# A one-core decoder block: raw first tiles, channel sums in column groups, last weight slabs in pieces

## The chip, the core and the metric

The program runs on one core of a Trainium2 chip. The metric is the time of one execution in microseconds (us) on the device. TensorE (PE in the rows) multiplies matrices into eight PSUM banks, VectorE (DVE) and ScalarE (ACT) work element by element, GpSimd (POOL) prepares constants, and SyncE (SP) issues most of the DMA transfers. Each engine runs its own instructions in order and waits for the others by semaphores.

## The reference

One decoder layer for 256 tokens of width 1024, all in float32:

```python
h = rms_norm(x, g_mix)                       # x * rsqrt(mean(x^2) + eps) * gain
proj = h @ w_in                              # 1024 x 9232: q, k, v, z, beta/a (16 columns), qd, kd, vd, 2 gates
qkv = silu(causal_depthwise_conv(proj[q, k, v], conv_w))
q = l2_normalize(q) * 128 ** -0.5;  k = l2_normalize(k)       # per head of 128 channels
beta = sigmoid(beta_in);  g = -exp(a_log) * softplus(a_in + dt_bias)
oa = rms_norm(gated_delta_rule(q, k, v, beta, g)) * silu(z)
od = rms_norm(diff_attention(qd, kd, vd, lam, rel_bias))
x = x + (sigmoid(gate_a) * oa + sigmoid(gate_b) * od) @ w_o
h2 = rms_norm(x, g_ffn)
top_w, top_i = softmax(top4(h2 @ w_router + b_router))        # 4 of 32 experts per token
x = x + sum over chosen e of top_w * (swiglu(h2 @ w_up[e] + b_up[e]) @ w_down[e] + b_down[e])
```

## The kernel before

**Front.** SyncE loads x in two transfers of 128 rows, then w_in in 18 pieces of 512 columns (2 MB each, three places in a ring in SBUF, L433). ScalarE sums the squares of x (L583), VectorE and ScalarE take the inverse root (L820 to L825), VectorE scales the rows of x (L831), TensorE turns them (L1235), and VectorE multiplies by the gain while it writes hT, the normalised x with channels on partitions (L837). TensorE opens with 20 products that nobody reads (L1228).

**Tiles.** The channels of k, q and v are 24 tiles of 128 channels (L1274): 8 products a tile, weights as the stationary operand, hT with all 256 tokens moving. Tile t waits for the piece that holds it and until tile t-2 has been taken out of its PSUM bank (ScalarE, L639). VectorE applies the convolution (L860, L862), ScalarE the tanh (L609), VectorE the SiLU product (L870), ScalarE squares it (L615), and TensorE sums the squares over the channels four tiles later: `nsum`, two products whose stationary operand is the block of squares and whose moving operand is one column of ones (L1294). A list `sched` sets the order that all engines follow: after which tile the item `ba` stands (16 columns of w_in for beta and a: hT stationary, 16 moving columns, L1301), `gc` (the running sum of the decays, L1307), `gr` (turns, L1313), `E` (decay matrices on VectorE and ScalarE, L929, L664), `nr` (inverse roots). After the tiles come 24 projections with tokens on partitions (`pj`, L1284), between whose halves the delta rule and the attention are woven in, then w_o (L1418) and the router.

**Experts.** The weights of the 32 experts are 192 slabs of 2 MB, four of w_up (two rows of 2048 columns per partition) and two of w_down per expert, in a ring of 11 places. SyncE (L389) issues a slab when its place is free: the first 11 as places of the front die, the others when TensorE has used the slab before. Per expert TensorE does the bias (L1535), 32 up products in pairs on the two column halves of the array (L1544), the gather of the next expert's tokens (L1491) and their turn (L1498), the turn of the gates (L1559), the combination of the expert before (L1504), the turn of the activations (L1566) and 16 down products in pairs (L1581). The loop body holds two experts, `half` 0 and 1. The output goes out in four stores (L467 on SyncE, L805 on ScalarE).

## Time and profile before

| | |
|---|---|
| median of 3 runs | 1284.97 us (1281.85 to 1285.1) |
| the profiled execution | 1285.55 us, of which the span is 1283.8 us |
| TensorE busy | 1236.9 us (96%) |
| VectorE, ScalarE, GpSimd busy | 368.4, 286.0, 42.6 us |
| HBM read | 449.21 MB, 351 GB/s over the span |
| of the profiled execution, outside the span | 1.75 us (1285.55 - 1283.8) |

The span is what the trace covers; the execution's time is a little longer. A share is an average over stages: the front moves some 70 MB in 377 us, the expert loop some 380 MB in 885 us. In the rows a product of float32 operands shows as two records of TensorE, a turn (transpose) as one.

### The profile page before, as it was taken

To read this page: it belongs to the slowest core of one execution; us is meant where nothing else is said; L and a number is where in the kernel's file an instruction comes from. 1 tells how busy PE (TensorE), PEld (TensorE's weight loads), DVE (VectorE), ACT (ScalarE), POOL (GpSimd) and SP (SyncE) were. 2 spreads that over 40 slices of the span, in tenths; PEclk is the share of its full clock that TensorE was granted. 3 is DMA by queue.
4 is the path that set the end of the run, shared out by engine and by line. 5 is a ranking of instruction groups with operands and counts; after the bars stand their busy time and mean duration, and the time that the engine had idled before them with its cause. 6 is when DMAs were issued, how large, how long until landed. Compare 5 with 4: busy or idle time off the path is not lost.

```text
span 1283.8 us, 14575 instructions
## 1 busy us (share of the span) xinstructions
PE 1236.9 (96%) x5600; PEld 554.0 (43%) x5600; DVE 368.4 (29%) x1060; ACT 286.0 (22%) x564; POOL 42.6 (3%) x98
## 2 busy tenths in 40 slices
PE   8999999999999999999999999999999999999987
PEld 7887466654443333333333333333333333333332
DVE  4666815665341221111211112211111112111111
ACT  3331122252122121122211122211112211211112
POOL 3400010101000000000000000000000000000000
PEclk8999999999999999999999999999999999999999
DMA  7733541376669999999999999999999999999996
GB/s 239 204 132 94 193 135 71 136 290 248 251 254 426 429 428 429 428 429 428 429 428 428 428 429 427 430 427 428 429 428 429 428 429 428 429 428 429 427 430 267
DMA packets 57292, 451.93 MB, mean 352 GB/s; under 512 B 10456, under 2 KB 10584, under 8 KB 32560
## 3 DMA queue, kind: packets, MB, share of 16 engines
q1 hardware_dynamic: 53552, 447.24, 84.0%
q0 software_dynamic: 1120, 3.56, 1.2%
q10 hardware_dynamic: 2592, 0.79, 0.3%
q8 instruction: 14, 0.23, 0.1%
q14 instruction: 14, 0.11, 0.0%
HBM read 449.21 MB, written 1.97 MB: 351 GB/s over the span
## 4 chain that ended last, share of the span: by engine, by line
PE 67%; DMA 26%; DVE 3%; ACT 2%; SPq 1%; issue 1%; ACTq 0%; DVEq 0%
DMA ring<-in_w_up_dram 23%; PE pb L1544 20%; PE pb L1581 14%; PE pb L1284 11%; PE pb L1274 6%; PE pb L1504 4%; PE pb L1491 2%; PE pb L1418 2%; PE pb L1260 2%; DMA ring<-in_w_down_dram 2%; PE pb L1498 1%; SPq L389 1%; PE pb L1566 1%; DMA ring<-in_w_in_dram 1%; ACT buf_b L798 1%
## 5 line engine op out<-in xcount | busy, mean ns | idle before, releaser
L1544 PE MATMUL pb<-ring,buf_a 128*64 128x512 f32 x2048 | 461.6, 595 | 27.1 <-DMA ring<-in_w_up_dram 26.9
L1544 PEld LDWEIGHTS pb<-ring,buf_a 128*64 128x64 f32 x2048 | 147.9, 137 | 295.9 <-issue 274.1
L1581 PE MATMUL pb<-ring,buf_b 128*64 128x512 f32 x1024 | 227.0, 595 | 8.0 <-ACT buf_b L798 7.1
L1207 DVE TENSOR_SCALAR buf_a<-pb 128x256 f32<-128x256 f32 x64 | 26.9, 421 | 712.9 <-PE pb L1544 712.9
L1284 PE MATMUL pb<-ring 128*128 128x512 f32 x384 | 171.4, 594 | 0.0
L1581 PEld LDWEIGHTS pb<-ring,buf_b 128*64 128x64 f32 x1024 | 70.4, 137 | 142.5 <-issue 123.3
L776 ACT ACT_TABLE_LOAD x32 | 41.1, 1283 | 302.4 <-PE pb L1491 302.4
L1284 PEld LDWEIGHTS pb<-ring 128*128 128x128 f32 x384 | 70.3, 190 | 76.1 <-issue 75.1
L1274 PE MATMUL pb<-ring 128*128 128x256 f32 x384 | 90.2, 390 | 1.0 <-ACT ring L639 0.6
L1274 PEld LDWEIGHTS pb<-ring 128*128 128x128 f32 x384 | 73.5, 195 | 11.1 <-ACT ring L639 0.7
L800 ACT COPY buf_b<-pb 128x512 f32<-128x512 f32 x32 | 18.7, 585 | 222.3 <-PE pb L1581 222.3
L1504 PE MATMUL pb<-buf_b 64*128 64x512 f32 x264 | 65.6, 615 | 0.8 <-ACT buf_b L800 0.8
L1491 PE MATMUL pb<-xt,plan 128*64 128x512 f32 x264 | 62.7, 592 | 0.8 <-DVE plan L1151 0.8
L792 ACT ACTIVATE buf_a<-buf_a 128x256 f32<-128x256 f32 x64 | 26.7, 417 | 155.0 <-DVE buf_a L1207 155.0
L792 ACT ACT_TABLE_LOAD x32 | 41.1, 1283 | 0.6
L862 DVE SCALAR_TENSOR_TENSOR ring<-ring,par 128x255 f32<-128x255 f32 (+2 forms) x72 | 36.1, 501 | 2.6
L1491 PEld LDWEIGHTS pb<-xt,plan 128*64 128x64 f32 x264 | 20.5, 137 | 36.3 <-issue 36.3
L1504 PEld LDWEIGHTS pb<-buf_b 64*128 64x128 f32 x264 | 22.8, 186 | 22.5 <-issue 22.5
L1260 PEld LDWEIGHTS pb<-ring 128*128 128x128 f32 x240 | 29.0, 192 | 6.2 <-issue 6.2
L1213 DVE SCALAR_TENSOR_TENSOR buf_b<-buf_a 128x256 f32<-128x256 f32 x64 | 27.2, 425 | 12.1 <-DVE buf_a L1210 8.2
L1210 DVE TENSOR_TENSOR buf_a<-buf_a 128x256 f32<-128x256 f32 x64 | 27.2, 425 | 9.7 <-ACT buf_a L792 5.9
L1260 PE MATMUL pb<-ring 128*128 128x128 f32 x240 | 29.2, 275 | 0.0
(286 smaller groups left out, 804.6 us busy)
## 6 DMA issues: line engine op xcount, KB each, us to landing
ring<-in_w_up_dram SPq DMA_DIRECT2D x128, 2048.0 KB, 29.7
ring<-in_w_down_dram SPq DMA_DIRECT2D x64, 2048.0 KB, 25.1
ring<-in_w_in_dram SPq DMA_DIRECT2D x18, 2048.0 KB, 7.8
ring<-in_w_o_dram SPq DMA_DIRECT2D x2, 2048.0 KB, 12.1
xt<-in_x_dram SPq DMA_DIRECT2D x2, 512.0 KB, 4.2
ring<-t_rows POOLq DMA_DIRECT2D x4, 256.0 KB, 5.1
ring<-in_b_gate_dram POOLq DMA_DIRECT2D x1, 1024.0 KB, 6.7
out_dram<-xt ACTq DMA_DIRECT2D x2, 256.0 KB, 2.9
```

What stands on the lines that cost most here:

```text
L776: sc.copy(xgt, pb[:, 3, :]).then_inc(s_xgt, 1)
L792: sc.activation(sgm[:, 256 * n_:256 * n_ + 256], glu[:, 256 * n_:256 * n_ + 256], ACT.Sigmoid, scale=ALPHA).then_inc(s_sgm, 1)
L862: ins = v.scalar_tensor_tensor(out=a[:, d:], in0=src[:, 0:T - d], scalar=conv_c[:, 3 - d, tap:tap + 1], in1=a[:, d:], op0=ALU.mult, op1=AL ...
L1210: v.tensor_tensor(sgm[:, cols], sgm[:, cols], glu[:, cols], ALU.mult).then_inc(s_mdve, 1)
L1213: v.scalar_tensor_tensor(out=act[:, cols], in0=lin[:, cols], scalar=1.0, in1=sgm[:, cols], op0=ALU.add, op1=ALU.mult).then_inc(s_actv, 1)
L1260: ins = mm(psA[:, h], lhs(h), rhs(h), start=True, stop=True)
L1274: ins = mm(pb[:, t % 2, 0:T], w[:, c, (t % 4) * P:(t % 4) * P + P], hT[:, c, :], start=(c == 0), stop=(c == KC - 1))
L1284: ins = mm(pb[:, q % 2, :], hT[:, c, b * P:(b + 1) * P], piece_at(n)[:, c, :], start=(c == 0), stop=(c == KC - 1))
L1491: ins = mm(pb[64 * n_:64 * n_ + 64, 3, :], sel[:, b, :], xt[:, b, 512 * n_:512 * n_ + 512], start=(b == 0), stop=(b == NB - 1), skip_group ...
L1504: return mm(pb[:, 4 + 2 * b + n_, :], GT[rows, b * P:(b + 1) * P], ys[rows, :], start=False, stop=True, skip_group_check=True)
L1544: ins = mm(pb[64 * hf:64 * hf + 64, n_, :], xg[:, c, :], slot(m)[:, at_:at_ + 512], start=False, stop=(c == KC - 1), skip_group_check=True)
L1581: ins = mm(pb[64 * hf:64 * hf + 64, 2, :], actT[:, j, hf_in, :], slot(m)[:, at_:at_ + 512], start=(c == 0), stop=(c == KC - 1), skip_group ...
```

## The change

**Start.** x comes in two halves of 512 channels for all tokens; between them SyncE loads the first tile's weights in two halves (256 KB each), then the second tile's (512 KB), the 16 columns of beta and a, and the rest of the first piece; the small parameters that ScalarE used to issue follow on SyncE's queue, g_mix goes to ScalarE's. TensorE opens with 10 products, turns x as it comes and VectorE multiplies by the gain (xT). Tiles 0 and 1 (`NRAW`) are computed from xT, without the inverse root of the rows. The root is turned into a row per token (`rr_rows`), and VectorE multiplies by it when it takes these tiles out of PSUM; hT is made from xT and `rr_rows` in two halves for tile 2 and later.

**Channel sums.** `nsum` and `ba` swap their operands: 8 or 16 stationary columns (for `nsum` a window of `pick`, which holds one column of ones among zeros) and 128 moving tokens, the two blocks of tokens in the column groups at partitions 0 and 64. The rows are copied by ScalarE and turned back by TensorE (`bt`, `nc`/`nt`). `ba`, `gc`, `gr`, `E` and `nr` stand one or two tiles later.

**Experts.** The last w_up slab is loaded in two halves by columns, the last w_down slab in three pieces, each with a semaphore. In `half` 1 of the loop, the gather and the turn of the next expert's tokens stand one slab earlier.

```diff
-    WARM = 20
+    WARM = 10
+    NRAW = 2
...
-    extra = {2: [("ba",)], 4: [("gc",)], 5: [("gr",)], 8: [("E",)], 12: [("nr", 0)], 19: [("kq", 0, 0)], 20: [("kq", 0, 1)],
-             21: [("kq", 1, 0)], 22: [("kq", 1, 1)]}
+    extra = {3: [("ba",)], 4: [("bt",)], 6: [("gc",)], 7: [("gr",)], 9: [("E",)], 12: [("nc", 0)], 13: [("nt", 0)], 14: [("nr", 0)],
+             19: [("kq", 0, 0)], 20: [("nc", 1), ("kq", 0, 1)], 21: [("nt", 1), ("kq", 1, 0)], 22: [("kq", 1, 1)]}
...
-                sp.dma_start(slot(s), slab(s)).then_inc(s_slab[s % PERIOD], 16)
-
-            sp.dma_start(rows2[0:8, :], g_mix[0:1].rearrange("a (t p) -> (a t) p", p=P)).then_inc(s_gmx, 16)
+                m = s % PERIOD
+                if s == LAST_UP:
+                    sp.dma_start(column_half(slot(s), 0), column_half(slab(s), 0)).then_inc(s_slab[m], 16)
+                    sp.dma_start(column_half(slot(s), 1), column_half(slab(s), 1)).then_inc(s_upb, 16)
+                elif s == LAST_DOWN:
+                    sp.dma_start(slot(s)[:, 0:2 * D], slab(s)[:, 0:2 * D]).then_inc(s_slab[m], 16)
+                    sp.dma_start(slot(s)[:, 2 * D:3 * D], slab(s)[:, 2 * D:3 * D]).then_inc(s_dnb[0], 16)
+                    sp.dma_start(slot(s)[:, 3 * D:4 * D], slab(s)[:, 3 * D:4 * D]).then_inc(s_dnb[1], 16)
+                else:
+                    sp.dma_start(slot(s), slab(s)).then_inc(s_slab[m], 16)
+                    if m == LAST_UP % PERIOD:
+                        sp.sem_inc(s_upb, 16)
+                    elif m == LAST_DOWN % PERIOD:
+                        sp.sem_inc(s_dnb[0], 16)
+                        sp.sem_inc(s_dnb[1], 16)
...
-            for b in range(NB):
-                sp.dma_start(xt[:, b, :], x[0, b * P:(b + 1) * P, :]).then_inc(s_x[b], 16)
-            for n in range(NPIECE + 2):
...
+            for i in range(2):
+                sp.dma_start(xt[:, :, 512 * i:512 * i + 512], x_half(i)).then_inc(s_x[i], 16)
+                sp.dma_start(*first_tile_half(i)).then_inc(s_w0[i], 16)
+            sp.dma_start(piece_at(0)[:, :, P:2 * P], w_piece(0)[:, :, P:2 * P]).then_inc(s_w1, 16)
+            sp.dma_start(wba[:, :, :], win[:, C_BA:C_BA + 2 * H].rearrange("(k p) n -> p k n", p=P)).then_inc(s_wba, 16)
+            sp.dma_start(piece_at(0)[:, :, 2 * P:], w_piece(0)[:, :, 2 * P:]).then_inc(s_piece[0], 16)
+            sp.dma_start(rowbuf[:, 384:384 + NBUCK], rel_bias.rearrange("b h -> h b")).then_inc(s_rbld, 16)
+            sp.dma_start(dtb, dt_bias[0:1, :].to_broadcast([P, H])).then_inc(s_small, 16)
+            sp.dma_start(alog, a_log[0:1, :].to_broadcast([P, H])).then_inc(s_small, 16)
+            for i, src in enumerate((lambda_q1, lambda_k1, lambda_q2, lambda_k2)):
+                sp.dma_start(lamrow[:, i, :], src[0:1, :].to_broadcast([P, 64])).then_inc(s_lamld, 16)
+            for n in range(1, NPIECE + 2):
...
-            dve.wait_ge(s_ss, NB)
-            link(v.tensor_scalar(ss, ss, 1.0 / D, EPS, ALU.mult, ALU.add))
-            roots("x", rr, ss, rt2)
-            for b in range(NB):
-                v.tensor_scalar(xn[:, b, :], xt[:, b, :], rr[:, b:b + 1], None, ALU.mult).then_inc(s_xn, 1)
             dve.wait_ge(s_gmt, 1)
             link(v.tensor_copy(gmix_c, pb[:, 7, 0:8]))
             for i in range(4):
                 b, c0 = i % 2, 4 * (i // 2)
                 dve.wait_ge(s_tr, i + 1)
-                v.tensor_tensor(hT[:, c0:c0 + 4, b * P:(b + 1) * P], pb[:, 2 + i, :].rearrange("p (c t) -> p c t", c=4),
-                                gmix_c[:, c0:c0 + 4, None].to_broadcast([P, 4, P]), ALU.mult).then_inc(s_hT, 1)
+                v.tensor_tensor(xT[:, c0:c0 + 4, b * P:(b + 1) * P], pb[:, 2 + i, :].rearrange("p (c t) -> p c t", c=4),
+                                gmix_c[:, c0:c0 + 4, None].to_broadcast([P, 4, P]), ALU.mult).then_inc(s_xT, 1)
+            dve.wait_ge(s_ss, 4)
+            link(v.tensor_tensor(ss, ssx[:, 0, :], ssx[:, 1, :], ALU.add))
+            link(v.tensor_scalar(ss, ss, 1.0 / D, EPS, ALU.mult, ALU.add))
+            roots("x", rr, ss, rt2)
+            dve.sem_inc(s_rrk, 1)
...
+            def take_raw_tile(t):
+                dve.wait_ge(s_pj, t + 1)
+                v.tensor_tensor(raw[:, t, :], pb[:, t, 0:T], rr_rows, ALU.mult).then_inc(s_pjf, 1)
+            dve.wait_ge(s_rrr, 1)
+            dve.wait_ge(s_xT, 4)
+            take_raw_tile(0)
+            for i in range(2):
+                v.tensor_tensor(hT[:, 4 * i:4 * i + 4, :], xT[:, 4 * i:4 * i + 4, :], rr_rows[:, None, :].to_broadcast([P, 4, T]), ALU.mult).then_inc(s_hT, 1)
...
+            def x_turn(i):
+                pe.wait_ge(s_x[i], 16)
+                for b in range(NB):
+                    for c in range(4):
+                        ins = nc.tensor.transpose(pb[:, 2 + 2 * i + b, c * P:(c + 1) * P], xt[:, b, (4 * i + c) * P:(4 * i + c + 1) * P], ident)
+                    ins.then_inc(s_tr, 1)
+            x_turn(0)
+            for _ in range(3):
+                mm(pb[:, 0, 0:P], ident, ident, start=True, stop=True)
+            def params_turn():
+                pe.wait_ge(s_par, 16 * 6)
+                nc.tensor.transpose(pb[:, 6, 0:96], par_rows[0:96, :], ident[0:96, 0:96])
+                nc.tensor.transpose(pb[:, 6, 128:146], rows2[0:18, :], ident[0:18, 0:18]).then_inc(s_ptr, 1)
+            def rr_rows_turn():
+                pe.wait_ge(s_rrk, 1)
+                for b in range(NB):
+                    ins = nc.tensor.transpose(pb[:, 7, P + b * P:2 * P + b * P], rr[:, b:b + 1].to_broadcast([P, P]), ident)
+                ins.then_inc(s_rrp, 1)
...
-                    pe.wait_ge(s_piece[n % 3], piece_count(n))
-                    w = piece_at(n)
+                    if t == 1:
+                        pe.wait_ge(s_w1, 16)
+                    elif t >= 2:
+                        pe.wait_ge(s_piece[n % 3], piece_count(n))
+                    w, rows = piece_at(n), xT if t < NRAW else hT
                     for c in range(KC):
                         if t == 0 and c % 4 == 0:
-                            pe.wait_ge(s_hT, 2 + c // 2)
-                        ins = mm(pb[:, t % 2, 0:T], w[:, c, (t % 4) * P:(t % 4) * P + P], hT[:, c, :], start=(c == 0), stop=(c == KC - 1))
+                            pe.wait_ge(s_xT, 2 + c // 2)
+                            pe.wait_ge(s_w0[c // 4], 16)
+                        elif t == 0 and c == 2:
+                            x_turn(1)
+                        elif t == 1 and c == 0:
+                            params_turn()
+                            rr_rows_turn()
+                        elif t == NRAW and c % 4 == 0:
+                            pe.wait_ge(s_hT, 1 + c // 4)
+                        ins = mm(pb[:, t % 2, 0:T], w[:, c, (t % 4) * P:(t % 4) * P + P], rows[:, c, :], start=(c == 0), stop=(c == KC - 1))
...
+                    h = i % H
                     for b in range(NB):
-                        c = 432 * (i // 8) + b * H + i % 8
-                        ins = mm(pb[:, 7 - i // 8, c:c + 1], sqb[:, i % 4, b * P:(b + 1) * P], ones[:, :], start=True, stop=True)
+                        ins = mm(pb[64 * b:64 * b + H, 7 - i // H, 0:P], pick[:, 7 - h:15 - h], sqb[:, i % 4, b * P:(b + 1) * P], start=(h == 0), stop=(h == H - 1), skip_group_check=True)
                     ins.then_inc(s_nmm, 1)
+                elif it[0] == "nt":
+                    pe.wait_ge(s_nrow, it[1] + 1)
+                    for b in range(NB):
+                        ins = nc.tensor.transpose(pb[:, 7 - it[1], 432 + H * b:432 + H * b + H], norm_rows[it[1]][b], ident[0:H, 0:H])
+                    ins.then_inc(s_nt, 1)
                 elif it[0] == "ba":
                     pe.wait_ge(s_wba, 16)
                     pe.wait_ge(s_parc, 1)
+                    for c in range(KC):
+                        for b in range(NB):
+                            ins = mm(pb[64 * b:64 * b + 2 * H, 6, 0:P], wba[:, c, :], hT[:, c, b * P:(b + 1) * P], start=(c == 0), stop=(c == KC - 1), skip_group_check=True)
+                    ins.then_inc(s_bar, 1)
...
+                            if half == 1 and (c, n_) == (6, 1):
+                                pe.wait_ge(s_upb, arrived)
...
-                            if (c, n_) == (3, 1):
+                            if (c, n_) == (3 - 2 * half, 1):
+                                pe.wait_ge(s_xg, 2 * k + 2)
                                 gather(k + 1)
-                            elif (c, n_) == (5, 1):
+                            elif (c, n_) == (5 - 2 * half, 1):
...
+                            if half == 1 and c >= 6:
+                                pe.wait_ge(s_dnb[c - 6], arrived)
```

TensorE at the start, before: rows_normalised is VectorE's L831, hT_blocks_ready its L837, w_piece_loaded_0 the first 2 MB.

```order
L1230 MATMUL pb<-consts,ring 128x8 [waits g_mix_loaded]
L1235 MATMUL pb<-consts,buf_a 128x128 [waits rows_normalised]
L1235 MATMUL pb<-consts,buf_a 128x128 x3
L1239 MATMUL pb<-consts,ring 128x96 [waits params_loaded]
L1240 MATMUL pb<-consts,ring 128x18
L1235 MATMUL pb<-consts,buf_a 128x128 [waits rows_normalised]
L1235 MATMUL pb<-consts,buf_a 128x128 x3
L1235 MATMUL pb<-consts,buf_a 128x128 [waits rows_normalised]
L1235 MATMUL pb<-consts,buf_a 128x128 x3
L1235 MATMUL pb<-consts,buf_a 128x128 [waits rows_normalised]
L1235 MATMUL pb<-consts,buf_a 128x128 x3
L1274 MATMUL pb<-ring 128x256 [waits hT_blocks_ready,w_piece_loaded_0]
```

TensorE at the start, now: x_half_loaded is a half of x, scaled_xT_blocks_ready a quarter of xT, rr_ready the inverse root, hT_halves_ready a half of hT.

```order
L1367 MATMUL pb<-ring 128x256 [waits first_tile_half_loaded_0,scaled_xT_blocks_ready]
L1367 MATMUL pb<-ring 128x256
L1304 MATMUL pb<-consts,xt 128x128 [waits x_half_loaded_1]
L1304 MATMUL pb<-consts,xt 128x128 x7
L1367 MATMUL pb<-ring 128x256 x2
L1367 MATMUL pb<-ring 128x256 [waits first_tile_half_loaded_1,scaled_xT_blocks_ready]
L1367 MATMUL pb<-ring 128x256 x3
L1314 MATMUL pb<-consts,ring 128x96 [waits params_loaded,second_tile_loaded]
L1315 MATMUL pb<-consts,ring 128x18
L1321 MATMUL pb<-consts,sm 128x128 [waits rr_ready]
L1321 MATMUL pb<-consts,sm 128x128
L1367 MATMUL pb<-ring 128x256 x8
```

The first tile no longer stands behind the inverse root; the root's turn (L1321) stands before tile 1, whose eight products are the last row, and the next row, tile 2, is the first that waits for hT.

SyncE's first transfers, before (L417 x, L433 pieces of w_in):

```order
L391 DMA ring<-in_g_mix_dram 8x128
L417 DMA xt<-in_x_dram 128x1024 x2
L433 DMA ring<-in_w_in_dram 128x8x512
L433 DMA ring<-in_w_in_dram 128x8x512 [waits w_piece_loaded_0]
L433 DMA ring<-in_w_in_dram 128x8x512
```

SyncE's first transfers, now:

```order
L452 DMA xt<-in_x_dram 128x2x512
L453 DMA ring<-in_w_in_dram 128x4x128
L454 DMA ring<-in_w_in_dram 128x8x128
L455 DMA wba<-in_w_in_dram 128x8x16
L456 DMA ring<-in_w_in_dram 128x8x256
L457 DMA ring<-in_rel_bias_dram 8x32x1
L458 DMA sm<-in_dt_bias_dram 128x8
L459 DMA sm<-in_a_log_dram 128x8
```

The 64 KB of beta and a (L455) stand ahead of the first piece's rest (L456), and the small parameters that follow it ahead of the second piece, on one queue.

TensorE round `ba` and the first `nsum`, before (L1301, L1294):

```order
L1301 MATMUL pb<-wba,ring 128x16 [waits params_ready,wba_loaded]
L1301 MATMUL pb<-wba,ring 128x16 x15
L1274 MATMUL pb<-ring 128x256 [waits w_piece_loaded_0,projections_taken]
L1274 MATMUL pb<-ring 128x256 x7
L1274 MATMUL pb<-ring 128x256 [waits w_piece_loaded_1,projections_taken]
L1274 MATMUL pb<-ring 128x256 x7
L1294 MATMUL pb<-ones,ring 128x1 [waits constants_built,norm_squares_ready]
L1294 MATMUL pb<-ones,ring 128x1
L1307 MATMUL pb<-sm,consts 128x8 [waits constants_built,g_ready]
L1307 MATMUL pb<-sm,consts 128x8
```

TensorE round `ba`, `bt` and the first `nsum`, now (L1399, L1404, L1387):

```order
L1399 MATMUL pb<-ring,wba 16x128 [waits params_ready,wba_loaded]
L1399 MATMUL pb<-ring,wba 16x128 x15
L1367 MATMUL pb<-ring 128x256 [waits w_piece_loaded_1,projections_taken]
L1367 MATMUL pb<-ring 128x256 x7
L1387 MATMUL pb<-ring,pick 8x128 [waits constants_built,norm_squares_ready]
L1387 MATMUL pb<-ring,pick 8x128
L1404 MATMUL pb<-consts,buf_b 128x16 [waits beta_a_rows_copied]
L1404 MATMUL pb<-consts,buf_b 128x16
L1367 MATMUL pb<-ring 128x256 [waits w_piece_loaded_1,projections_taken]
L1367 MATMUL pb<-ring 128x256 x7
L1387 MATMUL pb<-ring,pick 8x128 [waits norm_squares_ready]
L1387 MATMUL pb<-ring,pick 8x128
```

`ba` stands after tile 3 instead of tile 2, its result is turned one tile later, and `gc` has moved from behind tile 4 to behind tile 6.

## Rows read from the trace of the kernel before

**Rows 1.** Windows of the expert loop: busy of each engine, granted clock, DMA share, GB/s.
```profile
380.00:382.00 2.00, 2.00 (x12) 0.73 (x10) 0.47 (x2) 0.00 (x0) 0.00 (x0) 1.00 0.00 0
420.00:860.00 440.00, 435.35 (x2050) 154.14 (x2048) 81.91 (x254) 91.26 (x149) 0.00 (x0) 1.00 1.01 429
860.00:1262.00 402.00, 372.57 (x1724) 135.71 (x1720) 62.94 (x195) 76.38 (x121) 0.00 (x0) 1.00 1.01 428
```

**Rows 2.** Waits: TensorE's own, then SyncE's: us in total, times, longest.
```profile
PE pb L1544 <- DMA ring<-in_w_up_dram: 26.9, 41, 2.0
PE pb L1274 <- ACT ring L639: 0.6, 1, 0.6
SPq L389 <- PE pb L1581: 623.2, 38, 26.2
```

**Rows 3.** Chain that ended last, first 130 us: start us, us, what.
```profile
2.16 10.26 DMA ring<-in_w_in_dram
12.47 10.63 PE pb L1274 x48
23.09 4.45 PE pb L1301 x32
27.54 9.49 PE pb L1274 x32
37.03 0.34 PE pb L1294 x4
37.37 0.45 PE pb L1307 x4
37.83 3.56 PE pb L1274 x16
...
100.63 3.45 PE pb L1274 x16
...
123.93 3.44 PE pb L1284 x8
```

**Rows 4.** The same chain in the expert loop.
```profile
404.94 6.87 PE pb L1544 x32
```

**Rows 5.** Windows round the 16-column product (columns as in rows 1).
```profile
28.00:29.00 1.00, 1.00 (x4) 0.82 (x3) 0.67 (x4) 0.20 (x1) 1.00 (x9) 0.50 0.24 67
33.00:34.00 1.00, 1.00 (x6) 0.90 (x5) 0.20 (x2) 0.38 (x2) 0.00 (x0) 1.00 0.74 117
```

**Rows 6.** Opening TensorE products of L1228, 3.6 to 4.6 and 6 to 7 us: ns min/median/max.
```profile
L1228 PE MATMUL pb<-consts x7: 421/421/421, 3.3 to 4.5; 128*128 128x128 f32 x7
L1228 PE MATMUL pb<-consts x11: 275/275/275, 5.8 to 7.0; 128*128 128x128 f32 x11
```

**Rows 7.** Timeline of the start: start us, us, engine, line, what.
```profile
5.07 1.06 ACT L583 ACTIVATE buf_a<-xt 128x1024 f32<-128x1024 f32 x1 [0.45 <-DMA xt<-in_x_dram]
7.50 0.17 DVE L828 TENSOR_SCALAR sm<-sm 128x2 f32<-128x2 f32 x1 [7.50 <-ACT buf_a L583]
8.93 1.42 DVE L831 TENSOR_SCALAR buf_a<-xt,sm 128x1024 f32<-128x1024 f32 x2
```

**Rows 8.** Groups by shape: busy us, mean ns (VectorE, two 1024-column operands).
```profile
L977 DVE TENSOR_TENSOR ring<-ring,pb 128x1024 f32<-128x1024 f32 x4 | 4.9, 1221 | 24.5 <-PE pb L1260 24.5
```

**Rows 9.** DMA: a window of first loads; SyncE's eight small stores; ScalarE's queue, 27 to 28 us.
```profile
7.00:8.00 1.00, 1.00 (x11) 0.88 (x9) 0.34 (x2) 0.56 (x3) 0.00 (x0) 1.00 1.02 381
119.65 3.81 SPq L429 DMA_DIRECT2D m_blocks<-ring  x8
q10 hardware_dynamic: 145, 0.03, 14.3%
```

**Rows 10.** Timeline of the end (TensorE).
```profile
1262.69 3.65 PE L1544 MATMUL pb<-ring,buf_a 128*64 128x512 f32 x16 [0.56 <-DMA ring<-in_w_up_dram]
1269.53 7.09 PE L1581 MATMUL pb<-ring,buf_b 128*64 128x512 f32 x32 [0.22 <-ACT buf_b L798]
```

96 lines of the change are left out of this document (59 added, 37 removed).

## The prediction

> **What bounds the kernel now.** I read the windows of the expert loop first. The DMA moves 428 to 429 GB/s in 420 to 860 us as in 860 to 1262 us [rows 1], although TensorE is idle for 4.65 us in the first of these and for 29.4 us in the second. The waits say the same from both sides: TensorE waits 26.9 us for w_up slabs, and SyncE waits 623.2 us for TensorE to free places, which costs nothing while transfers are queued [rows 2]. The stream's start is set by the front: in 380 to 382 us nothing moves [rows 1], since the 11 places are full until the first slab is used. After that the end is fixed by bytes: 181 slabs of 2.097 MB at 428.5 GB/s are 886 us, and 383 + 886 is 1269, a little before the second half of the last down products needs the last slab [rows 10]. So TensorE's speed in the loop does not matter, but an earlier first use moves the whole stream, and so does what stands behind its last bytes.
>
> What sets the first use shows in the chain: from 12.47 us it is TensorE in nearly every step up to 130 us [rows 3], and it goes on so to the loop; TensorE's only other wait of the tiles is 0.6 us [rows 2]. A microsecond off TensorE's front is therefore a microsecond off the end. Before 12.47 us the chain is one transfer, the first 2 MB of w_in [rows 3].
>
> **Start.** Tiles 0 to 2 are 48 records in 10.63 us [rows 3], so tile 2 began at 12.47 + 7.09 = 19.56 us. Now: the first half of x lands at about 5.1 us, as 512 KB of x did [rows 7]; eight turns at 0.11 us (one record each, priced as the four of L1307 in 0.45 us [rows 3]) end at 6.0, VectorE's two scaled copies of 512 columns (half of 1.22 us each and a little [rows 8]) at 7.1, the first two steps of tile 0 (3.45 us a tile [rows 3]) at 8.0. The second half of x turns until 9.0 and is copied until 9.8, tile 0 ends at 11.6. The root starts behind VectorE's copies: 8.93 - 7.50 = 1.43 us [rows 7] and one more small operation, so 11.5. Its turn, then tile 1, end TensorE at 15.4. Beside tile 1 run ScalarE's copy, VectorE's taking of tile 0 (256 columns each; 0.8 us together, an estimate from the 1024 columns of rows 8 and a fixed part) and the halves of hT, 1.22 us each [rows 8]: 14.1 and 15.3. These hide behind tile 1 and behind tile 2's first half; without that cover they would cost 3.2 us.
>
> The other condition of tile 2 is the rest of the first piece. Before, 3.2 MB had landed at 12.42 us at some 381 GB/s in packets of 2 and 4 KB [rows 3, 9]. Now the weights come in packets of 512 bytes and 1 KB, and the 1024 packets of 64 bytes for beta and a stand ahead. Eight stores of 256 packets went out in 3.81 us [rows 9], so 1024 packets cost at most 2 us; with smaller packets I add 1 to 3 us altogether and get 14 to 17. I take 16.2 for tile 2, a gain of 3.3 us. Bounds: 4.2 (15.4, TensorE alone) and nothing (below). The second piece is issued when the first has landed and takes some 7.5 us (2.1 MB at 381 GB/s and landing); tile 4 comes two tiles and `ba` later, 9 us, and covers it by 1.5 us.
>
> **`ba`.** 32 records in 4.45 us [rows 3] are 0.139 us each, though only 16 columns move. The swapped form moves 128 columns. A record of 512 columns costs 0.43 us on the full array [rows 3] and 0.215 us where two column halves alternate [rows 4], so 128 columns cost 0.107 us alone and 0.054 paired: 1.7 to 3.4 us. I take 2.0, near the paired row since the code alternates the two groups: a gain of 2.4 (1.0 to 2.75).
>
> **The clock.** Behind `ba`, two tiles took 9.49 us instead of 6.9 [rows 3], with a granted clock of 0.50, the 1.2 GHz level, at 28 us and of 1.00 again at 33 us [rows 5]; what the engine did before it fell was `ba` with its 16-column products. The new `ba` moves 128 columns a product, and products of 512 columns, also in column halves, ran at a granted 1.00 [rows 1]. I take the 2.6 us as gained; bounds 2.6 and, if the clock falls there again for as long, 0; if it stays low for two tiles longer, -6.9.
>
> **`nsum`.** Sixteen times, 0.34 us for four records and 3.56 instead of 3.45 for the tile behind it [rows 3], 0.45 in all. New: four records of 128 columns, 0.21 (paired) to 0.43, and a loading of 8 columns instead of 128. I take 0.27, so 16 x 0.18 = 2.9. The wait of 0.6 us [rows 2] comes of item `E`, where VectorE works for two to three tiles; TensorE will arrive 0.4 us earlier there and wait longer. Net 2.5 (0 to 3.4).
>
> **Added turns.** Six turns with few columns at 0.45 / 4 = 0.11 us, as the four records of L1307 [rows 3]: 0.7 us. Their rows come from ScalarE a whole tile earlier (3.45 us cover two short copies); without that cover each of three turns waits up to 1 us, and the tile products queue behind it on TensorE. `gc` needs ScalarE's and VectorE's chain behind `bt`. Before, it stood 9.8 us behind the end of `ba` (37.37 - 27.54 [rows 3]) and did not wait; now two tiles and their sums, 7.4 us. The bounds are 0 and 2.4; I take 0, since the lambdas of that chain are now loaded much earlier.
>
> **The loop's end.** The last up slab starts at 1262.69 us on landing, takes 3.65 us, and the down products run 7.09 us from 1269.53 without a wait [rows 10]. From 1262.69 everything is a chain of 21.1 us to the span's end, so pieces of the last down slab alone would bring nothing: its second half is needed at 1269.53 + 3.5 = 1273.0 and has landed. With column halves the first half of the columns (1.83 us) runs before the second has landed. The halves move in 2 KB packets, 381 against 428 GB/s [rows 1, 9], so the last lands 0.4 us later: 1.83 - 0.4 = 1.4 us gained (0 to 1.8; nothing if the turn of the gathered tokens still stood in between, which is why it moves). The last down piece then lands at about 1273, and its step starts at 1274. In the other odd experts the gather delays the release of a slab by 1.7 us (four products of 512 columns); the queue of transfers covers that, at worst 1 us once in the second expert, where it is shortest.
>
> **Sum.** 3.3 + 2.4 + 2.6 + 2.5 - 0.7 + 1.4 = 11.5 us off the profiled execution of 1285.55 us gives 1274.05. That execution is 0.6 us above the median of the runs, so I say 1274.
>
> **Rivals.**
>
> *The start runs at the lower clock.* The opening products take 421 ns until about 4.9 us and 275 afterwards [rows 6], which reads as the lower of the two levels and then the higher, after a run of products. Ten products end at about 4.7 us, and then come turns, gaps and three products. If the rise comes only with tile 1, tile 0 ends at 15.5, the root's turn and tile 1 (6.9 us for part of it) follow, and tile 2 starts at 19.5 as before: 1277.5. Against it, before, the engine did turns between gaps ahead of 12.47 us, and the tiles behind ran at 3.54 us each [rows 3], the higher level. Chance 20%. The Trainium skill (TensorE: Matmul & The Clock Gate, Part 4: PE-mode transpose) says that turns do not count as busy for the clock as products do. By that rule the turns of x would not help to raise the clock and this rival's 1277.5 would be the time; the trace, where turns stood behind a clock that was already high, cannot tell.
>
> *The column groups do not pair with 8 or 16 columns.* `ba` gains 1.0 and `nsum` nothing but its longer load: 3.3 + 1.0 + 2.6 - 0.3 - 0.7 + 1.4 = 7.3, so 1278.3. For it: the paired rows are all of 64 stationary columns. Against it: nothing in the row depends on the width. Chance 12%.
>
> *The gain does not arrive.* The stream could start at a time that the tiles do not set, by the inverse that goes through DRAM between tile 24 and the projections. Then only the end's 1.4 us remain: 1284. The chain [rows 3] shows no such wait. Chance 6%.
>
> *Small packets on the weights' queue (slower).* ScalarE's queue moved 145 packets in a microsecond at 27 us with the engines mostly free [rows 9]. If SyncE's queue is no faster with them, 1024 packets take 7.1 us instead of 2: the rest of the first piece lands at 21, 1.5 us later than tile 2 began before, and 1024 more stand ahead of the second piece, so tile 4 waits about 4 us, in which the clock falls and two tiles lose 6.9. Against the sum that is 11.5 - 4.8 - 4.0 - 6.9 = -4.2: 1290. It decides if small packets pass at under some 200 a microsecond; the eight stores of 256 packets in 3.81 us [rows 9] speak against it. Chance 7%.
>
> **How the numbers follow.** 55% for 1274, with its own range 1271 to 1276.5, and 20, 12, 6 and 7% for the rivals. 1270 to 1281 holds the first three but for their edges, some 82%, and takes in the lower bounds of single terms. A difference below 0.3% (3.9 us) cannot be told from none here. Faster by more: 0.55 + 0.20 + 0.12 = 0.87; within: 0.06; slower: 0.07.
>
> **What would show it.** Tile 0 starts at 7 us, tile 2 at 16, and its records are 0.215 us apart from the start; the clock stays at 1.00 from 23 to 35 us; `ba` takes 2 us, `nsum` with its tile 3.7; the first use of a slab comes at 371 us instead of 381 with the same 428 GB/s behind it; from the last up slab to the span's end it is 19.7 us instead of 21.1. The prediction is wrong if the stream's start moves by much less than the tiles do, if tile 4 waits for the second piece, or if the clock reads 0.50 anywhere in the tiles.

## The result: 2.2 us instead of 11

The changed kernel takes 1281.48 us (median of 11 executions, 1280.85 to 1282.97), the kernel before 1283.71 us in the same job (11 executions, 1281.64 to 1286.44): a ratio of 0.9982, interval 0.9975 to 0.9990. Predicted were 1274 us, in a range from 1270 to 1281. The two profiled executions are 1285.55 and 1281.48 us, spans 1283.8 and 1279.7: 4.1 us apart.

TensorE's timeline of the changed kernel, the start, the tiles and the first slab (start us, duration us, engine, line, what, number of records, and in brackets the idle time before with what ended it). L1296 are the opening products, L1367 the tiles, L1399 the product for beta and a, L1387 the channel sums, L1416 the turns of the gates' sums, L1377 the wide projections, L1649 the up products:

```profile
1.60 4.63 PE L1296 MATMUL pb<-consts 128*128 128x128 f32 x20 [1.60 <-POOL consts L524]
...
8.59 1.13 PE L1367 MATMUL pb<-ring 128*128 128x256 f32 x4 [0.35 <-DVE ring L887]
...
13.98 10.53 PE L1367 MATMUL pb<-ring 128*128 128x256 f32 x48
24.43 1.93 PE L1399 MATMUL pb<-ring,wba 128*16 128x128 f32 x32
27.44 3.69 PE L1367 MATMUL pb<-ring 128*128 128x256 f32 x16 [1.07 <-DMA ring<-in_w_in_dram]
...
35.25 0.39 PE L1387 MATMUL pb<-ring,pick 128*8 128x128 f32 x4
35.58 3.72 PE L1367 MATMUL pb<-ring 128*128 128x256 f32 x16
39.23 0.39 PE L1387 MATMUL pb<-ring,pick 128*8 128x128 f32 x4
...
44.97 1.31 PE L1416 MATMUL pb<-consts,sm 128*128 128x128 f32 x10 [0.93 <-DVE sm L986]
...
116.33 3.60 PE L1377 MATMUL pb<-ring 128*128 128x512 f32 x8
...
374.40 7.09 PE L1649 MATMUL pb<-ring,buf_a 128*64 128x512 f32 x32
```

Tiles 1 to 3 start at 13.98, so tile 2 starts at 13.98 + 10.45 / 3 = 17.46 us, 2.1 earlier than before [rows 3] and 1.3 later than predicted. `ba` has 1.93 us, as predicted. Three rows were not predicted: tile 4 waits 1.07 us for the second piece of w_in; from one `nsum` to the next, with the tile between, are 39.23 - 35.25 = 3.98 us, where the kernel before had 0.34 + 3.56 = 3.90 [rows 3]; and the turns of `gr`, behind `gc`, wait 0.93 us for VectorE. By the end of tile 4 at 31.06 the change is 6.0 us ahead of the profiled execution before (27.54 + 9.49 = 37.03 [rows 3]); from there to the projections it loses 2.8 of them again (116.33 - 31.06 = 85.27; before, 119.46 - 37.03 = 82.43). What stands at the projections arrives at the experts: from the first projection to the first slab's use are 374.40 - 116.33 = 258.07 us, before 377.53 - 119.46 = 258.07. The rival in which the gain does not arrive falls.

The end (L1649 up, L1689 down products), which answers [rows 10]:

```profile
1253.70 5.37 PE L1649 MATMUL pb<-ring,buf_a 128*64 128x512 f32 x24 [0.22 <-DMA ring<-in_w_up_dram]
1259.81 1.94 PE L1649 MATMUL pb<-ring,buf_a 128*64 128x512 f32 x8 [0.73 <-DMA ring<-in_w_up_dram]
1265.54 7.09 PE L1689 MATMUL pb<-ring,buf_b 128*64 128x512 f32 x32 [0.83 <-DMA ring<-in_w_down_dram]
```

The second column half runs alone, as intended. New is the last bracket: the down products stand 0.83 us for the slab before the last, where before they did not wait for a transfer.

### The profile page after: what moved, and what is told of

Read it like the earlier page. It is cut to its first block, busy times and chain, and to the rows that moved or that the text cites. A ratio compares the mean times of both kernels' runs of the same rounds, so it can differ in the third digit from the quotient of the medians.

```text
span 1279.7 us, 14633 instructions
## 1 busy us (share of the span) xinstructions
PE 1233.1 (96%) x5594; PEld 542.3 (42%) x5594; DVE 370.3 (29%) x1063; ACT 287.6 (22%) x573; POOL 46.2 (4%) x100
## 3 DMA queue, kind: packets, MB, share of 16 engines
q0 software_dynamic: 1120, 3.56, 1.0%
## 4 chain that ended last, share of the span: by engine, by line
PE 64%; DMA 26%; DVE 2%; ACT 2%; SPq 1%; issue 1%; ACTq 0%; DVEq 0%
DMA ring<-in_w_up_dram 22%; PE pb L1649 20%; PE pb L1689 14%; PE pb L1377 11%; DMA ring<-in_w_down_dram 4%; PE pb L1607 4%; PE pb L1367 3%; PE pb L1594 2%; PE pb L1521 2%; PE pb L1342 2%; PE pb L1601 1%; PE pb L1672 1%; SPq L414 1%; ACT buf_b L853 1%; PE pb L1665 1%
## 5 line engine op out<-in xcount | busy, mean ns | idle before, releaser
L1649 PE MATMUL pb<-ring,buf_a 128*64 128x512 f32 x2048 | 461.6, 595 | 25.8 <-DMA ring<-in_w_up_dram 25.8
L1649 PEld LDWEIGHTS pb<-ring,buf_a 128*64 128x64 f32 x2048 | 147.4, 137 | 294.9 <-issue 260.3
L1689 PE MATMUL pb<-ring,buf_b 128*64 128x512 f32 x1024 | 227.0, 595 | 8.9 <-ACT buf_b L853 6.9
L1377 PE MATMUL pb<-ring 128*128 128x512 f32 x384 | 171.4, 594 | 0.0
L1689 PEld LDWEIGHTS pb<-ring,buf_b 128*64 128x64 f32 x1024 | 71.1, 137 | 142.7 <-issue 122.9
L1377 PEld LDWEIGHTS pb<-ring 128*128 128x128 f32 x384 | 70.3, 190 | 76.1 <-issue 75.1
L1367 PE MATMUL pb<-ring 128*128 128x256 f32 x384 | 88.5, 383 | 2.0 <-DMA ring<-in_w_in_dram 1.1
L1367 PEld LDWEIGHTS pb<-ring 128*128 128x128 f32 x384 | 71.3, 190 | 14.2 <-issue 3.5
```

What stands on the lines that cost most here:

```text
L1367: ins = mm(pb[:, t % 2, 0:T], w[:, c, (t % 4) * P:(t % 4) * P + P], rows[:, c, :], start=(c == 0), stop=(c == KC - 1))
L1377: ins = mm(pb[:, q % 2, :], hT[:, c, b * P:(b + 1) * P], piece_at(n)[:, c, :], start=(c == 0), stop=(c == KC - 1))
L1649: ins = mm(pb[64 * hf:64 * hf + 64, n_, :], xg[:, c, :], slot(m)[:, at_:at_ + 512], start=False, stop=(c == KC - 1), skip_group_check=True)
L1689: ins = mm(pb[64 * hf:64 * hf + 64, 2, :], actT[:, j, hf_in, :], slot(m)[:, at_:at_ + 512], start=(c == 0), stop=(c == KC - 1), skip_group ...
```

## The experiments

### The kernel before, once more

No edit.

> The kernel before, profiled once more. The profile of before ended 1.84 us above the median of its later runs, so some term of the ledger may be an accident of that execution. Theory S (the stream of slabs varies from execution to execution, the front does not): the granted clock falls to 0.50 behind the beta and a product again, the first up product starts at 377.5 +- 0.3 us again, and what differs lies behind it. Rival F (the fall of the clock comes in some executions only): the clock stays at 1.00 behind that product and the first up product starts near 374.9.

Measured: 1281.42 us, the span 1279.7, mean granted clock 1.000 (1.000 is the 2.4 GHz level all through the execution). That is the changed kernel's span. Its chain that ended last (start us, us, what), the first wide projection on TensorE's timeline, and one window (columns as in [rows 1]):

```profile
11.83 10.60 PE pb L1274 x48
22.43 3.48 PE pb L1301 x32
25.90 7.00 PE pb L1274 x32
```

```profile
115.33 3.60 PE L1284 MATMUL pb<-ring 128*128 128x512 f32 x8
```

```profile
28.00:29.00 1.00, 1.00 (x6) 0.90 (x5) 0.00 (x0) 0.97 (x3) 0.71 (x5) 1.00 0.14 43
```

The clock is at 1.00, the 2.4 GHz level, where the first profile had 0.50 [rows 5]; `ba` takes 3.48 instead of 4.45 us, two tiles 7.00 instead of 9.49 [rows 3]. Rival F holds. The fall of the clock is in the execution, not in the kernel as such. The 93 executions of the kernel before that ran beside the experiments fall into groups by their mean clock:

| mean clock | executions | us |
|---|---|---|
| 1.000 | 27 | 1281.5 to 1283.0, median 1281.9 |
| 0.998 and 0.999 | 35 | 1283.1 to 1284.7, median 1283.8 |
| 0.996 and 0.997 | 31 | 1284.6 to 1286.3, median 1285.3 |

Of the changed kernel's eleven, eight are at 1.000 (median 1281.45) and three at 0.999. At equal clock the two kernels are half a microsecond apart (1281.9 and 1281.45); what the change saves in the median is mostly the fall.

### What the clock falls behind

The old product in the changed kernel:

```diff
 elif it[0] == "ba":
-    for c in range(KC):
-        for b in range(NB):
-            ins = mm(pb[64 * b:64 * b + 2 * H, 6, 0:P], wba[:, c, :], hT[:, c, b * P:(b + 1) * P], ...)
-    ins.then_inc(s_bar, 1)          # and the copy of the rows, and their turn
+    for b in range(NB):
+        for c in range(KC):
+            ins = mm(pb[:, 6, 384 + 16 * b:400 + 16 * b], hT[:, c, b * P:(b + 1) * P], wba[:, c, :], ...)
```

> After, with the old beta and a product alone (32 products of 16 moving columns, token rows as weights) at the same place. Theory (the clock falls behind this product, in a part of the executions: the kernel before had 1281.5 to 1282.5 us in executions at a mean clock of 1.000, 1283.4 to 1284.3 at 0.999, 1284.7 to 1286.1 at 0.997): at equal clock it takes 3.48 instead of 1.93 us, so 1282.9 us, and some executions show a mean clock of 0.997 to 0.999 and 2 to 4 us more, so a median above 1283. Rival (the fall comes from how the kernel before starts, not from this product): all executions at 0.999 or 1.000 and within 1 us of 1282.9.

Measured: median 1283.68 us (1281.28 to 1287.07, 12 executions), ratio 1.0002 (0.9989 to 1.0015). Seven executions have a clock of 0.997 or 0.998 and 1283.3 to 1287.1 us. Windows of the profiled one; the product runs from 24.68 to 28.5 us:

```profile
26.00:27.00 1.00, 1.00 (x11) 1.00 (x10) 0.93 (x3) 0.00 (x0) 0.00 (x0) 1.00 1.06 391
27.00:28.00 1.00, 1.00 (x10) 1.00 (x9) 0.79 (x2) 0.00 (x0) 0.00 (x0) 0.90 1.16 361
28.00:30.00 2.00, 2.00 (x8) 1.73 (x8) 0.00 (x0) 0.00 (x0) 0.00 (x0) 0.50 1.01 270
```

The fall is back, at the end of the 16-column product. In this execution it comes a second time, behind waits of 0.69 and 0.74 us before the tile at 43.86 us, which takes 5.41 us; so not all of the longer time is the product's. One number missed: at a clock of 1.000 four executions took 1281.3 to 1281.7 us, not 1282.9. With the longer product tile 4 starts at 28.51 us and has no wait for the second piece. So at equal clock the new `ba` gave the changed kernel nothing that these few executions show: of its 1.6 us (3.48 less the 1.86 us from its start to tile 4 where nothing waits, in a kernel below) the wait took 1.07 back.

The new product in the kernel before (the same edit the other way round, with the copy and the turn a tile later):

> The kernel before with the new beta and a product alone (channel rows in two column groups, copied and turned). Theory (the product with 16 moving columns brings the fall of the clock): no execution under 0.999, and 1281.7 (before at full clock) less 1.55 for the product plus 0.3 for the turns, about 1280.4 us, in a spread of 1 us. Rival (the fall comes from the start of the kernel): the spread of 4 us with its groups of clock stays, and the median is 1.2 us under that of before, about 1282.8.

Measured: 1284.28 us (1282.35 to 1285.8, 12 executions), ratio 1.0003 (0.9993 to 1.0012), seven executions at 0.997 or 0.998. The theory as I wrote it falls: `ba` takes 1.93 us and the clock falls all the same. But it falls elsewhere. TensorE's timeline (L1319 is `gc`) and windows of this kernel:

```profile
34.06 0.61 PE L1319 MATMUL pb<-sm,consts 128*128 128x8 f32 x4 [1.64 <-DVE sm L919]
34.53 5.39 PE L1281 MATMUL pb<-ring 128*128 128x256 f32 x16
```

```profile
32.00:34.00 2.00, 0.42 (x5) 0.34 (x3) 0.90 (x5) 1.95 (x4) 0.00 (x0) 1.00 0.98 369
34.00:35.00 1.00, 0.94 (x6) 0.91 (x7) 0.01 (x1) 0.99 (x2) 0.00 (x0) 1.00 1.07 408
35.00:36.00 1.00, 1.00 (x4) 0.80 (x4) 0.76 (x4) 0.99 (x4) 0.00 (x0) 0.56 1.19 345
36.00:38.00 2.00, 2.00 (x7) 1.55 (x6) 1.87 (x5) 0.00 (x0) 0.00 (x0) 0.50 0.68 147
```

TensorE reaches `gc` 1.6 us before VectorE has the gates, and behind this gap a tile takes 5.39 us. The clock stands at the lower level for some 3.4 us here, and for some 6.8 us in the first profile of the kernel before (both added up from windows such as these). Half of that, 1.7 and 3.4 us, is an estimate of what a fall costs; the medians of the second and the third group of the table lie 1.9 and 3.4 us above that of the first.

So either the start of the kernel before brings the fall, or the wait does. The next kernel takes the wait away:

```diff
-             4: [("gc",)], 5: [("gr",)], 8: [("E",)]
+             6: [("gc",)], 7: [("gr",)], 9: [("E",)]
```

> The kernel before with the new beta and a product, and the sums of the gates, their turns and the decay matrices two, two and one tiles later, so that PE does not wait 1.64 us for VectorE there as it did with the new product alone (the clock fell right behind that wait in its profile). Theory (the clock falls behind a stretch in which PE has little to do, be it the old product with 16 moving columns or a wait): no wait over 0.5 us between the product and the end of the sums, no mean clock of 0.997 or less, and a median near 1280.5 (before at full clock 1281.8, less 1.55, plus 0.3). Rival (the fall comes from how the kernel before starts, whatever follows): mean clocks of 0.997 to 0.998 in a third or more of the executions and a median of 1282 or more.

Measured: 1281.06 us (1280.26 to 1281.94, 11 executions), ratio 0.9977 (0.9968 to 0.9986); no clock under 0.998, ten of eleven at 0.999 or 1.000. The rival falls: with the start of the kernel before untouched, the spread of 4 us is gone. The theory's median was 1280.5. The new product without a wait behind it is worth 3.3 us in the median (1284.37 to 1281.06), and 1.0 us where both are at a clock of 1.000 (median 1282.0 of four to 1281.0 of seven). The prediction's account of `ba` and the clock thus had the right direction where no wait follows closely, but not the size: its terms were 2.4 and 2.6 us.

What is not settled: when a gap brings the fall. Tile 4 of the changed kernel waits 1.07 us, two of the kernels below wait 1.99 and 1.74 us there, and their profiled executions stayed at 1.00. The kernel just shown waits 1.10 us at 62.94 us. Two more kernels below wait 1.62 us at `gr` and 1.90 us at the norm rows, and none of their executions is under 0.999. So a gap of this length is not enough by itself, and that the wait of 1.64 us brought the fall rests on its going when the wait went.

### The channel sums

The old sums in the changed kernel, without the copies and the turns of the norm rows:

```diff
-    ins = mm(pb[64 * b:64 * b + H, 7 - i // H, 0:P], pick[:, 7 - h:15 - h], sqb[:, i % 4, b * P:(b + 1) * P], ...)
+    c = 432 + b * H + h
+    ins = mm(pb[:, 7 - i // H, c:c + 1], sqb[:, i % 4, b * P:(b + 1) * P], pick[:, 7:8], start=True, stop=True)
```

> After, with only the channel sums put back: two products of one moving column for each head, no copy and no turn of norm rows. Theory (the column-group sums cost about as much as the old ones, because the tile behind them loses 0.2 us that it did not lose before; the turns and copies come on top): a sum and the tile behind it go from 3.97 back to 3.90 us, the first product of the wide projections starts 1.5 us earlier than in after (115.0 instead of 116.5), about 1280.0 us in all. The prediction's account (sixteen sums gain 2.5 us net in column groups): that product starts 2.5 us later than in after (119.0), about 1284.0 us in all.

Measured: 1280.34 us (1279.54 to 1287.99, 7 executions), ratio 0.9970 (0.9958 to 0.9982). The prediction's account would be 1284. The profile fell on the execution of 1287.99 us, which shows something else:

```profile
32.37 5.81 PE L1367 MATMUL pb<-ring 128*128 128x256 f32 x13 [5.70 <-DMA ring<-in_w_in_dram]
```

Here tile 4 stood 5.70 us for the second piece, which landed 18.0 us after its issue (13.4 in the changed kernel's profile), and then ran at the lower clock. How long that piece takes differs from execution to execution, and the changed kernel has no slack for it. For the sums another execution of the same kernel is the better one:

> The kernel with the old channel sums once more, for a profile: the first one fell on an execution in which the second piece of w_in landed 23 us after its issue. Theory (six of its seven executions took 1279.5 to 1280.6 us, 1.1 to 1.9 under after's median): a sum and its tile take 3.90 us as in before, the first product of the wide projections starts near 115.0. The prediction's account of the sums would have that product at 119.

Measured: 1280.79 us, one execution, mean clock 1.000. (The 23 us of the expectation are the median of the three pieces issued there; the second landed after 18.0.)

```profile
35.52 0.50 PE L1388 MATMUL pb<-pick,ring 128*128 128x1 f32 x4
35.89 3.70 PE L1367 MATMUL pb<-ring 128*128 128x256 f32 x16
39.42 0.50 PE L1388 MATMUL pb<-pick,ring 128*128 128x1 f32 x4
```

3.90 us from sum to sum, against 3.98 in the changed kernel. The projections start at 116.07 us, from tile 1 on 102.06 us instead of 102.35 (116.33 - 13.98): 0.3 earlier and not 1.5, since this execution waited 0.3 us longer for the second piece (1.39) and TensorE, being earlier, waits longer behind `E` (1.2 instead of 0.5). The direction is settled: the column groups cost time here. The size at the end is not: 0.7 us between the two profiled executions (1281.48 and 1280.79), 1.1 us between the medians.

Why they cost, the weight loads show (PEld is the load of the stationary operand; changed kernel):

```profile
35.25 0.10 PEld L1387 LDWEIGHTS pb<-ring,pick 128*8 128x8 f32 x4 [0.33 <-issue]
35.57 3.32 PEld L1367 LDWEIGHTS pb<-ring 128*128 128x128 f32 x16 [0.22 <-issue]
```

Four loads of 8 columns take 0.10 us, but the load path stands 0.33 us before them and 0.22 us before the next tile, for nothing that the trace names. The old sums, on the full array, have no such gaps; their rows show no idle time before the loads:

```profile
35.31 0.63 PEld L1388 LDWEIGHTS pb<-pick,ring 128*128 128x128 f32 x4
35.86 3.33 PEld L1367 LDWEIGHTS pb<-ring 128*128 128x128 f32 x16
```

So it is not any change between a tile and something else that costs, but the one to the column groups. To test whether that is paid for each product or for each change of form, the sums of two heads were put together:

```diff
-        if 4 <= t < 20:
-            sched.append(("nsum", t - 4))
+        if 4 <= t < 20 and t % 2:
+            sched += [("nsum", t - 5), ("nsum", t - 4)]
```

> After, with the column-group sums of two heads issued together behind every second tile instead of one head behind each. Theory (what eats the gain of the column groups is a loss at each change between a tile on all columns and sums on 64 columns): eight changes fall away, so 8 x 0.2 to 0.4 = 1.6 to 3.2 us off, first product of the wide projections at 113.1 to 114.7 instead of 116.3. Rival (a sum costs what it costs, 0.08 us a product and a slower tile behind it for each): within 0.3 us of after.

Measured: 1279.46 us (1278.74 to 1279.89, 10 executions), ratio 0.9971 (0.9962 to 0.9980), and the projections start at 114.41 us. From tile 1 on that is 101.14 instead of 102.35 us, although the wait at the turns of the gates' sums grew from 0.93 to 1.62. The 1.2 us gained and the 0.7 of that wait are 1.9, inside the theory's 1.6 to 3.2; the rival had 0.3. The price comes out of two distances; the second is from a kernel below with the same pairs (L1385 the sums):

```profile
42.26 0.61 PE L1385 MATMUL pb<-ring,pick 128*8 128x128 f32 x8
42.80 7.17 PE L1365 MATMUL pb<-ring 128*128 128x256 f32 x32
49.91 0.61 PE L1385 MATMUL pb<-ring,pick 128*8 128x128 f32 x8
```

One head and one tile are 3.98 us, two heads and two tiles 49.91 - 42.26 = 7.65; a tile alone is 3.45 [rows 3]. So a head and a change are 0.53, two heads and a change 0.75: 0.22 us for a head and 0.31 us for the change to the column groups and back (two distances for two unknowns, so nothing is left over to check them by). The prediction's 0.27 for a head was fair, and it had no term for the change, which is larger.

The Trainium skill has the rule (TensorEngine Tiling (Array Packing), Key Properties): a change of the tiling mode drains the engine, a change among the tiles of one mode does not. The traces agree, with 0.31 us for both changes together.

### The second piece

The six broadcasts (dt bias, a log, four lambdas) moved from SyncE's queue, ahead of the second piece, to GpSimd's:

```diff
-            sp.dma_start(dtb, dt_bias[0:1, :].to_broadcast([P, H])).then_inc(s_small, 16)     # and five more
+            pool.wait_ge(s_piece[0], 16)
+            pool.dma_start(dtb, dt_bias[0:1, :].to_broadcast([P, H])).then_inc(s_small, 16)   # and five more
```

> After, with the six broadcasts (dt bias, a log, four lambdas) on GpSimd's queue behind the first piece instead of SyncE's queue ahead of the second piece. Theory (on SyncE's queue the small packets hold back the second piece of w_in, which lands 13.5 us after its issue instead of 8): the second piece lands by 23 us, the fifth tile does not wait 1.07 us for it, and the first product of the wide projections starts near 115.4 instead of 116.5; about 1280.4 us in all. Rival (the packets of the broadcasts share the 16 DMA engines whatever queue they are on, or the gap is SyncE's own, issuing 2 MB pieces): the wait of 1.07 us stays within 0.3 us and the time is that of after, 1281.5.

Measured: 1284.27 us (1282.99 to 1285.72, 12 executions), ratio 1.0005 (0.9997 to 1.0014): slower than the changed kernel by 2.8 us, against theory and rival. The wait grew to 1.99 us; the piece landed 14.4 us after its issue (the 23.6 us in the next expectation belong to a later piece). DMA queues from 20 to 25 us (packets, MB, share of 16 engines; q1 is SyncE's, q0 GpSimd's):

```profile
q0 software_dynamic: 122, 0.11, 68.5%
q1 hardware_dynamic: 312, 0.64, 35.5%
```

122 packets with 0.11 MB took 68.5% of the engines, 0.45 us each (5 us x 16 x 0.685 / 122), and the piece got the rest. Next, ScalarE's hardware queue:

```diff
+            act_e.dma_start(dtb, dt_bias[0:1, :].to_broadcast([P, H])).then_inc(s_small, 16)  # behind the copy of rr_rows; and five more
```

> After, with the six broadcasts on ScalarE's hardware queue, behind the copy of the rr rows (13.7 to 14.6 us), where the kernel before had them in much the same stretch. On GpSimd's software queue the same broadcasts did not help: 34 to 64 packets in 2 us took 55 to 81% of the 16 engines there, and the second piece landed 23.6 us after its issue. Theory (hardware queues run side by side, and what held the piece in after was only the place behind the broadcasts on its own queue): the second piece lands by 23 us, the fifth tile does not wait, and the first product of the wide projections starts near 115.3 instead of 116.3 us; about 1280.3 us. Rival (broadcasts of small packets hold back the piece wherever they are): a wait of 1 us or more at the fifth tile stays, and the time is 1281.4 us or more.

Measured: 1282.23 us (1281.16 to 1283.7, 12 executions), ratio 0.9993 (0.9984 to 1.0001), and a wait of 1.74 us: the rival's time. So the queue alone was not it. The broadcasts themselves were cheaper there: from 20 to 25 us the view of the same queues reads

```profile
q10 hardware_dynamic: 400, 0.09, 8.3%
```

for ScalarE's queue (q10), 0.017 us of an engine for each packet (5 us x 16 x 0.083 / 400): 0.09 MB for 8.3% of the engines, where GpSimd's queue moved 0.11 MB for 68.5%. In the changed kernel the DMA stands almost idle while the piece is waited for; from 14 to 20 us:

```profile
DMA packets 680, 0.27 MB, mean 45 GB/s; under 512 B 611, under 2 KB 611, under 8 KB 680
q1 hardware_dynamic: 680, 0.27, 17.0%
```

611 packets under 512 bytes in 6 us, 17% of the engines. SyncE issues the second piece only when the first has landed (13.94 us), behind the broadcasts. Both were changed together:

```diff
-                if n == 1:
-                    sp.wait_ge(s_piece[0], 16)
-                elif n >= 3:
+                if n >= 3:
...
+            act_e.dma_start(rowbuf[:, 384:384 + NBUCK], ...)   # and the six broadcasts, behind the copy of rr_rows
```

> After, with the second and third piece of w_in issued right behind the first, without the wait for its landing, and the relative bias and the six broadcasts on ScalarE's queue behind the copy of the rr rows. In after and in the two kernels that moved the broadcasts the DMA engines stand at a share of 0.19 to 0.45 between 14 and 18 us or later, behind that wait and the small packets. Theory (the second piece is late because it is issued late and its first packets stand behind or beside the broadcasts): it lands by 22 us, the fifth tile starts without a wait right behind the beta and a product, the first product of the wide projections at 115.2 to 115.4 us; about 1280.3 us; the clock stays at 1.000 or 0.999. Rival A (the wait of 1.07 us is a pause that spares the clock: kernels with it show few falls, the kernel before without it many): the clock falls to 0.998 and less in a third or more of the executions, median 1282 or more. Rival B (the broadcasts delay the piece anyway): the wait stays over 0.7 us, 1281.4.

Measured: 1280.12 us (1278.03 to 1280.93, 11 executions), ratio 0.9971 (0.9962 to 0.9980), clocks of 0.999 and 1.000 only. Tile 4 starts right behind `ba`:

```profile
24.22 1.93 PE L1397 MATMUL pb<-ring,wba 128*16 128x128 f32 x32
26.08 3.72 PE L1365 MATMUL pb<-ring 128*128 128x256 f32 x16
```

```profile
DMA packets 1382, 2.15 MB, mean 358 GB/s; under 512 B 335, under 2 KB 335, under 8 KB 1382
q1 hardware_dynamic: 1063, 2.14, 98.1%
q10 hardware_dynamic: 319, 0.00, 3.4%
```

The second fence is the same stretch of 14 to 20 us: 2.15 MB instead of 0.27, and the 319 small packets of ScalarE's queue (q10) take 3.4% beside them. They carry next to no bytes, as most of them are the relative bias, which stands first on that queue. The broadcasts follow; from 20 to 25 us:

```profile
q1 hardware_dynamic: 630, 1.29, 73.2%
q10 hardware_dynamic: 632, 0.10, 10.8%
```

As many packets pass on one queue as on the other, and the weights move 0.26 MB a microsecond instead of 0.36 (2.14 / 6). By then the second piece had landed, 11.2 us after its issue at 8.40 us. The theory holds, rival A (the pause spares the clock) and rival B fall. Of the 1.07 us only 0.4 arrive at the projections (115.68 - 13.77 = 101.91 from tile 1 on, against 102.35), since the wait behind `E` grows from 0.5 to 1.2. The other 1.0 us by which the median is lower was not traced. No kernel here leaves out the wait for the first piece alone, so how much of the gain is the earlier issue and how much the free queue is not separated.

### The loop's end alone

The kernel before with the pieces of the last slabs and the earlier gather, nothing of the front:

```diff
+                if s == LAST_UP:
+                    sp.dma_start(column_half(slot(s), 0), column_half(slab(s), 0)).then_inc(s_slab[m], 16)
+                    sp.dma_start(column_half(slot(s), 1), column_half(slab(s), 1)).then_inc(s_upb, 16)
...
-                            if (c, n_) == (3, 1):
+                            if (c, n_) == (3 - 2 * half, 1):
+                                pe.wait_ge(s_xg, 2 * k + 2)
                                 gather(k + 1)
```

> The kernel before with the change's loop end alone: the last up slab in two column halves, the last down slab in three pieces, the gather of odd experts one slab ahead. From the pair of traces (theory): the last byte of the stream to the end of the span goes from 14.6 to 13.0 us and the pieces with 2 KB and 4 KB packets cost the stream 0.6 us, net -1.0 us. The prediction's term: -1.4 us, with 0.4 us for the packets. Rival (the gather one slab ahead makes the up products wait for tokens in the loop): some wait on the tokens at the odd experts' products and a time within 0.3 us of before.

Measured: 1282.3 us (1280.49 to 1284.28, 12 executions), ratio 0.9988 (0.9979 to 0.9998); the profiled execution has a span of 1278.8 us. From the first slab's use to the span's end are 1278.8 - 373.63 = 905.17 us, in the kernel before 1279.7 - 373.40 = 906.30 and, in its first profile, 1283.8 - 377.53 = 906.27; in the changed kernel 1279.7 - 374.40 = 905.30. So the end brings 1.0 to 1.1 us, whatever the clock did in the front. The rival with a wait in the loop has nothing for it.

### Towards a faster kernel

The paired sums, and the turns of the gates' sums and `E` two tiles later:

```diff
-             6: [("gc",)], 7: [("gr",)], 9: [("E",)]
+             6: [("gc",)], 9: [("gr",)], 11: [("E",)]
```

> After, with the sums of two heads together (as in the run before) and the 16 turns of the gates' sums two tiles later, the decay matrices behind them two tiles later too. In the paired kernel PE waits 1.62 us at those turns for VectorE's copy. Theory (VectorE is late by the chain of the beta and a product, and catches up within two tiles): the wait is gone, the first product of the wide projections starts near 112.8 instead of 114.4, about 1277.9 us. Rival (VectorE is the bound of the stretch, 3.5 of 3.9 us a tile, and the wait moves to a later tile): within 0.4 us of the paired kernel's 1279.46.

Measured: 1279.93 us (10 executions, 1278.64 to 1281.6 but for two of 1284.13 and 1289.09 at clocks of 0.997 and 0.996), ratio 0.9981 (0.9963 to 0.9998). The wait of 1.62 us is gone, but TensorE now waits 1.6 us at the turn of the first norm rows, whose copy stands behind the exponentials of `E` on ScalarE. The projections start 0.1 us earlier than in the paired kernel, 1.0 us earlier counted from tile 1. The rival was nearer: the wait moved. What held up the two long executions was not profiled.

With the pieces first as well:

> Paired sums, the later turns of the gates' sums, and the pieces first. If all three theories hold: the first product of the wide projections near 111.7 us and about 1276.8 us in all. If only the pairs count: 1279.4. If the pause at the fifth tile spares the clock: a spread of 4 us with mean clocks of 0.997 to 0.999 and a median above 1279.

Measured: 1278.14 us (1277.44 to 1278.46, 5 executions), ratio 0.9959 (0.9946 to 0.9973); all at a clock of 1.000. The projections start at 113.79 us, 99.46 from tile 1 on. Less than the sum of the three, for the wait on TensorE's side that is left:

```profile
PE pb L1390 <- ACT buf_b L697: 1.9, 1, 1.9
```

L1390 is the turn of the norm rows, L697 ScalarE's copy of them. One tile later:

```diff
-             12: [("nc", 0)], 13: [("nt", 0)], 14: [("nr", 0)]
+             12: [("nc", 0)], 14: [("nt", 0)], 15: [("nr", 0)]
```

> Paired sums, later turns, pieces first (the fastest kernel so far), with the turn of the first norm rows one tile later, where PE waited 1.9 us for ScalarE's copy of these rows, itself late by the exponentials of the decay matrices. Theory: that wait goes, but the next tile then waits for ScalarE's copy of a raw tile until 68.3 us, 0.8 us of it, so 1.0 us is left: first product of the wide projections near 112.8 instead of 113.8, about 1277.1 us. Rival (ScalarE and VectorE bound this stretch): within 0.3 us of 1278.1.

Measured: 1276.72 us (1276.18 to 1277.85, 5 executions), ratio 0.9948 (0.9934 to 0.9963), 4.8 us under the changed kernel's median. The wait is gone and a wait of 0.6 us for a raw tile has come in its place, as the theory said; from tile 1 to the projections are 111.48 - 13.16 = 98.32 us. This is the version to keep.

## Why the prediction was wrong, step by step

Four steps failed: the base, the cover of the second piece, the price of `nsum`, and the wait behind the added turns that was set to 0. The start and the loop's end came smaller than priced.

The base. The sum was made against one execution of 1285.55 us, in which the clock had fallen; of the 93 executions 31 are like it and 35 lie between. Against one at full clock the same ledger begins at 1281.4. Then `ba` costs 3.48 us and not 4.45, and behind it there is nothing to win. Its 4.45 us held 0.97 us of the lower clock, so 3.6 of the sum's 11.5 us (0.97 and the 2.6 of the clock) were a fall that only part of the executions have. That the clock would stay up with the new `ba` was right for the changed kernel's eleven executions, none of which is under 0.999.

Start, 3.3 us. Measured 2.1 against that execution, 1.5 against the one at full clock (tile 2 ends at 13.98 + 2 x 3.48 = 20.95 instead of 22.43). The step that failed is the first: the turns of x were to begin when its first half lands, at 5.1. It landed at 5.39 us, but the ten opening products, 20 records 0.2 us apart and of 421 ns or more each, ran until 6.2 us, and tile 0 began at 8.59 instead of 7.1. I had them end at 4.7 us; seven records from 3.3 to 4.5 us [rows 6] give more than four microseconds for twenty. TensorE alone set tile 2, at 17.46 us where I had 15.4 for it; the rest of the first piece had landed by 13.94 us, ahead of the 14 to 17 that I allowed. The rival of a start at the lower clock did not come: the products behind the first turns took 275 ns from 7.4 us on, and tile 0 had ended at 13.4 us, not at 15.5. The column of the granted clock is no witness here, since it reads 1.00 from the start, the opening products included.

`ba`, 2.0 us. Measured 1.93. That swapped columns pair was right, also with 16 stationary columns; so the rival that they do not pair falls, though for `nsum` its number (0.3 us lost) was the nearer one.

The cover of the second piece, "covers it by 1.5 us". This failed, and a wait of tile 4 was one of the signs that the prediction named for being wrong. The piece took 13.4 us from its issue instead of 7.5, behind broadcasts that pass at some 100 packets a microsecond (611 in 6 us). I had put small packets into a rival at 7%, with the right place (the weights' queue) and the right limit (under 200 a microsecond), and dismissed it by eight stores that passed faster (some 550 packets a microsecond from 121 to 124 us of that trace). The 1024 packets of beta and a, on which I set it, did pass fast (1031 packets under 512 bytes between 8 and 10 us); the broadcasts were the slow ones.

`nsum`, net 2.5 us. The mis-sized step. A head's sums cost 0.22 us, under the predicted 0.27, but each change from the full array to the column groups and back costs 0.31, and there are sixteen. The whole is 0.53 instead of the old 0.45: 1.3 us lost where 2.5 were to be won. The term for the change was missing altogether. The row that I took the pairing from has 32 products of one form behind one another [rows 4] and shows the pairing without its price.

Added turns, 0.7 us. Measured 0.64 (0.22 + 2 x 0.21). The wait that I bounded by 0 to 2.4 us and set to 0 came, 0.93 us, not at `gc` but one tile later, where the gates' sums are copied by VectorE behind a whole convolution.

The loop's end, 1.4 us. Measured 1.0 to 1.1. I let the down products start as before; they now wait 0.83 us for the slab before the last (0.82 in the kernel with this part alone), where TensorE comes earlier than the slab.

At full clock, then: 1.5 from the start, 1.6 from `ba`, less 1.1 for the second piece and 2.8 in the remaining tiles (sums, turns, the wait at `gr`), which is 0.8 us later at the projections by these terms and 1.0 by the timelines (116.33 against 115.33); and 1.0 us earlier at the end. The spans are equal, 1279.7 and 1279.7.

## What to carry to other kernels

Put products on column groups together, since each change from and to the full array cost 0.31 us here, by one head and by two between; a gain of 0.18 us per item is gone if every item changes twice. Before a microsecond is priced from one profile, look at the mean clock of several executions of the same kernel: a term that only some of them have belongs into the sum with their share. When a front is made earlier, ask of each transfer whether it is issued early enough, not only whether its bytes would pass: 2 MB issued behind a wait, with 600 small packets ahead, came 1.07 us late, and issued at once, with the packets on another queue, in time.

## What the runs showed of the hardware

The granted clock fell to 0.50 for some 3.5 to 7 us behind a product of 16 moving columns and behind gaps (0.7, 1.64 and 5.70 us), in part of the executions of the same kernel only. Other gaps, of 1.07 to 1.99 us, were followed by none in their profiles. In the kernel before with the new `ba` and the wait of 1.64 us taken away, no execution had a mean clock below 0.998.

Broadcasts of one row to 128 partitions took 68.5% of the engines for 0.11 MB in 5 us on GpSimd's software queue (0.45 us of an engine for each packet), and 8.3% for 0.09 MB on ScalarE's hardware queue (0.017 us). They were not free there either: while 632 of their packets passed beside 630 of the weights, the weights moved 0.26 MB a microsecond instead of 0.36.

The load path of TensorE stood 0.33 us before four loads of 8 columns in column groups and 0.22 us before the next tile; before the old sums on the full array it did not stand.
